# Tiles turned by DMA transfers instead of TensorE products, with loads, gate products and the last group's norms moved

## The edit

Turning is done by DMA transfers with transposition, issued from ScalarE's queue, SBUF to SBUF, 256 KB each: 32 for s_aT and 64 for s_cT. The identity, the turning products, the PSUM bank that they used and the copies out of it are gone; p comes already turned from the host. The ring of normed tiles has three buffers instead of two, the ring of PSUM banks eight instead of seven. The first projection weights are issued after the first tile's norm, s_wv and s_dmask later. Ten gate products instead of eight are made in the last steps of the dilated attention, and four weight slots instead of two are loaded ahead of them. x of group 0 and the seventh slot are loaded after y. For the last group the norms c are made in the ple of the group ahead and turned into s_mxT, the second half of down finishes one tile after another, and the last additions are on VectorE instead of GpSimd.

```diff
-FILL = {52: (1,), 53: (0, 1), 54: (0, 1), 55: (0, 1), 56: (0,)}
+FILL = {51: (1,), 52: (0, 1), 53: (0, 1), 54: (0, 1), 55: (0, 1), 56: (0,)}
+N_EARLY = 5
...
-                    an = [sb(phf, f"an{i}", [128, D], BF16) for i in range(2)]
+                    an = [sb(phf, f"an{i}", [128, D], BF16) for i in range(3)]
...
# SyncE: order of loads
-            e.dma_start(out=identb[:], in_=identb_d[:, :]).then_inc(ident_in.up(("ident",), by=16), 16)
...
-                if m == 3:
+                if m == 10:
                     e.dma_start(out=dmask[:], in_=dmask_d[:, :]).then_inc(dmask_in.up(("dmask",), by=16), 16)
...
-                    load_slot(0)
-                    load_slot(1)
+                    for l in range(4):
+                        load_slot(l)
                 if dc == N_DIL + DLAG - 2:
                     w.wait_ge("dprojV", N_DIL - 1)
                     w.wait_ge("g0_end")
-                    load_slot(2)
-                    load_slot(3)
                     load_a(0)
                     load_slot(4)
                     load_slot(5)
-                    load_x(0)
-                    load_slot(6)
...
             load_y(0)
+            load_x(0)
+            load_slot(6)
...
# GpSimd
-            e.dma_start(out=wqk[0][:], in_=wN_d[0].rearrange("p (k n) -> p k n", k=8)).then_inc(wqk_in[0].up(("wqk", 0), by=16), 16)
...
                 norm_rstd(t)
-                if t == 1:
+                if t == 0:
+                    e.dma_start(out=wqk[0][:], in_=wN_d[0].rearrange("p (k n) -> p k n", k=8)).then_inc(wqk_in[0].up(("wqk", 0), by=16), 16)
+                if t == 3:
                     e.dma_start(out=wv[:], in_=wNV_d.rearrange("p (k n) -> p k n", k=8)).then_inc(wv_in.up(("wv",), by=16), 16)
...
-                w.wait_ge("ptr", g - 1)
-                e.dma_start(out=pb[:], in_=p_d[g * 512:(g + 1) * 512, :].rearrange("(t p) n -> p t n", p=128)).then_inc(
-                    pb_in.up(("pb", g), by=16), 16)
+                w.wait_ge("pp_end", g - 2)
+                e.dma_start(out=pT[g % 2][:], in_=p_d[:, g * 512:(g + 1) * 512].rearrange("(k p) s -> p k s", p=128)).then_inc(
+                    pT_in[g % 2].up(("pT", g), by=16), 16)
...
-                    for hf in range(2):
+                    for hf in range(2 if g < NG - 1 else 0):
                         w.wait_ge("mm_p", g, tt, hf)
...
# TensorE
-                    if m < 8:
-                        if i < 2:
-                            proj("kq"[i], m, 2)
-                    elif m < N_NA:
+                    if 8 <= m < N_NA:
                         proj("kkqq"[i], m, i % 2)
                     if 1 <= m < 9:
                         proj_v(m - 1, i)
-                    if m < 7:
-                        transpose_norm(4 * (m + 1) + i)
+                    if m < 8 and i in (1, 2):
+                        proj("kq"[i - 1], m, 2)
...
-                for c in range(4, 8):
+                for c in range(N_EARLY, 8):
                     gate(0, c)
...
-                    if 2 <= c <= 5:
-                        transposes("ctr", "c", g - 1, c - 2)
-                    if c == 6:
-                        p_transposes(g - 1)
...
+                    steps = [(i, tt) for i in range(4) for tt in range(4)]
+                    if g == NG - 1 and hf:
+                        steps = [(i, tt) for tt in range(4) for i in range(4)]
+                    for i, tt in steps:
...
# ScalarE
+            def turn_norm(t):
+                w.wait_ge("an", t)
+                e.dma_start(out=aT[:, :, t * 128:(t + 1) * 128], in_=an[anr.held(t)][:], transpose=True).then_inc(
+                    aT_in[t % 3].up(("aT", t), ("free", "an", t), by=16), 16)
...
             for t in range(6):
                 norm_square(t)
-                if t >= 2 and t % 2 == 1:
-                    norm_out(t - 2)
+                if t >= 2:
+                    turn_norm(t - 2)
...
                     if m < 7:
-                        if i % 2:
-                            norm_out(4 * (m + 1) + i)
+                        turn_norm(4 * (m + 1) + i)
                         norm_square(4 * (m + 1) + i + 2)
...
-            def evac(key, kind, g, tt):
-                w.wait_ge(key, g, tt)
-                if kind == "c":
+            def turn(kind, g, tt):
+                i = cnr.held(kind, g, tt)
+                w.wait_ge("cn", kind, g, tt)
+                dst = cT
+                if kind == "c" and g == NG - 1:
+                    dst = mxT
+                    w.wait_ge("wo_end", g)
+                elif kind == "c":
                     w.wait_ge("ple_end", g - 1)
                 else:
                     w.wait_ge("up_end", g)
-                e.copy(out=cT[:, :, tt * 128:(tt + 1) * 128], in_=ptr_b.rearrange("p (c j) -> p c j", c=8)).then_inc(
-                    act_done.up(("cT", kind, g, tt), ("free", "psT", key, g, tt)), 1)
+                e.dma_start(out=dst[:, :, tt * 128:(tt + 1) * 128], in_=cn[i][:], transpose=True).then_inc(
+                    cT_in[i].up(("cT", kind, g, tt), ("free", "cn", kind, g, tt), by=16), 16)
...
                     if g > 0 and 2 <= c <= 5:
-                        evac("ctr", "c", g - 1, c - 2)
-                    if g > 0 and c == 6:
-                        p_evac(g - 1)
+                        turn("c", g - 1, c - 2)
...
                     if g > 0:
-                        evac("etr", "e", g - 1, tt)
+                        turn("e", g - 1, tt)
                     square("c", 0, g, tt, ("h1", g, tt))
...
+                    if g == NG - 2 and tt < 4:
+                        turn("c", g + 1, tt)
                     if tt > 0:
                         square("f", 2, g, tt - 1, ("h3", g, tt - 1))
...
                 for tt in range(4):
                     square("e", 1, g, tt, ("h2", g, tt))
+                    if g == NG - 1:
+                        turn("e", g, tt)
...
# VectorE
+                        if g == NG - 1:
+                            hs = hh[g % 2][:, tt, hf * 512:(hf + 1) * 512]
+                            w.wait_ge("mm_p", g, tt, hf)
+                            e.tensor_tensor(out=hs, in0=hs, in1=mm_[i][:], op=ALU.add).then_inc(
+                                dve_done.up(("h3", g, tt, hf), ("free", "mm", "p", g, tt, hf)), 1)
+                    if g == NG - 2:
+                        normed("c", 0, g + 1, tt)
                     if tt > 0:
                         final(g, tt - 1)
```

## The program it belongs to

```python
a = rms_norm(h, g_mix)
qa, ka, va, qd, kd, vd, gate_na, gate_dil = split(a @ w_in)
y_na  = merge(neighborhood_attention(qa, ka, va, rpb))          # 8 heads of 64
y_dil = merge(dilated_attention(rotary(qd), rotary(kd), vd))    # 12 heads of 64
mixed = sigmoid(gate_na) * (y_na @ w_branch_na) + sigmoid(gate_dil) * (y_dil @ w_branch_dil)
h = h + mixed @ w_out
c = rms_norm(h, g_mlp)
h = h + square(relu(c @ w_up)) @ w_down
e = rms_norm(h, g_ple)
h = h + sigmoid(e @ w_ple_gate) * (p @ w_ple_proj)
return rms_norm(h, g_final)
```

## Baseline

| what | before |
|---|---|
| median of 3 runs, us | 2380.53 (2374.22 to 2390.51) |
| the profiled execution's own time, us | 2385.25 |
| its span, slowest core (core 4), us | 2384.2 |
| spans of the eight cores, us | 2350.7 to 2384.2 |
| granted TensorE clock, mean of a core | 0.964 to 0.971 |
| TensorE busy, us | 2131.1 (89%) |
| TensorE busy in 0 to 100 us | 50.3 |
| TensorE busy in 800 to 1180 us | 345.0 |
| TensorE busy in 1200 to 1220 us | 19.9 |
| TensorE busy, granted clock in 2200 to 2240 us | 23.1, 0.74 |
| first product of a projection starts at, us | 34.2 |
| turning products of s_an (L841): busy, idle before | 21.9, 28.4 |
| DMA share in 0 to 100 us | 0.52 to 0.71 |
| DMA share in the groups | 0.39 to 0.75 |
| a tile of x, 512 KB: issue to landing, median us | 4.6 |
| a weight slot, 1024 KB: issue to landing, median us | 6.0 |
| eight products 128x512 in the groups, us | about 1.7 |
| product of ple: sigmoid, multiplication, norm of a tile, us | 0.60, 0.69, 1.28 |

### Its profile

How to read it: one execution, slowest core, us unless ns; L and a number is a source line. 1 busy time by engine, 2 the same in 40 slices (tenths; PEclk the granted TensorE clock), 3 DMA queues, 4 the chain that set the end, 5 groups by cost and what they waited for, 6 DMA issues and landing times.

```text
span 2384.2 us, 37547 instructions; the slowest of 8 cores (2350.7 to 2384.2 us)
## 1 busy us (share of the span) xinstructions
PE 2131.1 (89%) x12806; PEld 1070.2 (45%) x13040; DVE 1032.8 (43%) x1470; ACT 893.9 (37%) x1424; POOL 678.3 (28%) x681
## 2 busy tenths in 40 slices
PE   3788787688879869999999999999999999999796
PEld 1344444355545534444444444444444444444343
DVE  3567777355764624315315314323423423423423
ACT  3466886143445452304304314313313313322312
POOL 3352334653574233004104104203203202302103
PEclk9999999899999979999999999999999999999898
DMA  6637898588677556533742743643553553553250
GB/s 176 194 115 194 195 211 172 130 160 162 132 154 159 132 181 236 177 146 133 234 159 110 237 166 124 208 183 140 182 207 141 160 212 127 169 187 141 97 168 36
DMA packets 90441, 390.20 MB, mean 164 GB/s; under 512 B 9488, under 2 KB 36112, under 8 KB 61456
## 3 DMA queue, kind: packets, MB, share of 16 engines
q1 hardware_dynamic: 82000, 350.55, 44.0%
q0 software_dynamic: 8256, 37.23, 11.4%
HBM read 370.44 MB, written 67.11 MB: 184 GB/s over the span
## 4 chain that ended last, share of the span: by engine, by line
PE 75%; DMA 8%; issue 5%; DVE 4%; POOL 3%; ACT 3%; SPq 2%; DVEq 0%; ACTq 0%; POOLq 0%
PE bank L1117 19%; PE bank L1129 18%; PE bank L1143 5%; PE bank L1155 4%; PE bank L1079 4%; PE bank L1074 4%; PE bank L944 3%; PE bank L854 3%; PE bank L930 3%; DMA s_cs<-cs_keep 3%; PE bank L1087 2%; DMA y_keep<-s_yst 2%; DMA s_xb<-x 2%; PE bank L909 1%; PE bank L864 1%
## 5 line engine op out<-in xcount | busy, mean ns | idle before, releaser
L1117 PE MATMUL bank<-s_cT,s_slot 128*128 128x512 bf16 x2007 | 442.5, 380 | 2.3 <-issue 0.2
L1129 PE MATMUL bank<-s_slot,s_uT 128*128 128x512 bf16 x2001 | 440.9, 379 | 2.5
L1117 PEld LDWEIGHTS bank<-s_cT,s_slot 128*128 128x128 bf16 x2048 | 200.8, 98 | 242.7 <-issue 2.2
L1129 PEld LDWEIGHTS bank<-s_slot,s_uT 128*128 128x128 bf16 x2048 | 200.4, 98 | 241.6
L787 POOL TENSOR_SCALAR s_stat<-s_stat 128x1 f32<-128x1 f32 x96 | 26.9, 280 | 958.7 <-ACT s_junk L1337 955.4
L1629 DVE TENSOR_TENSOR s_uT<-s_sg 128x512 bf16<-128x512 f32 x256 | 177.3, 693 | 276.9 <-ACT s_sg L1373 276.9
L1337 ACT ACTIVATE s_junk<-s_hh 128x1024 bf16<-128x1024 f32 x96 | 101.3, 1056 | 485.5 <-DVE s_hh L1607 453.1
L1607 DVE TENSOR_TENSOR s_hh<-bank,s_hh 128x512 f32<-128x512 f32 x128 | 88.4, 690 | 435.6 <-PE bank L1129 384.0
L1373 ACT ACTIVATE s_sg<-bank 128x512 f32<-128x512 f32 x256 | 152.8, 597 | 299.5 <-PE bank L1117 297.8
L710 POOL TENSOR_TENSOR s_AB<-s_t 128x512 bf16<-128x512 f32 x96 | 169.3, 1784 | 165.0 <-DVE s_t L1514 125.7
L930 PE MATMUL bank<-s_aT,s_wdl 128*128 128x512 bf16 x723 | 183.6, 399 | 27.3 <-DVE s_t L1514 16.2
(11 more groups left out here) (108 smaller groups left out, 2707.6 us busy)
## 6 DMA issues: line engine op xcount, KB each, us to landing
s_slot<-wSb SPq DMA_DIRECT2D x192, 1024.0 KB, 6.0
wSb<-wS POOLq DMA_DIRECT2D x24, 1024.0 KB, 13.2
s_cs<-cs_keep SPq DMA_DIRECT2D x48, 512.0 KB, 5.6
s_xb<-x SPq DMA_DIRECT2D x32, 512.0 KB, 4.6
s_hh<-x SPq DMA_DIRECT2D x8, 2048.0 KB, 21.1
out<-s_hh SPq DMA_DIRECT2D x32, 512.0 KB, 9.9
s_bias<-rpbx SPq DMA_DIRECT2D x8, 1472.0 KB, 12.8
aT_keep<-s_aT SPq DMA_DIRECT2D x8, 1024.0 KB, 8.6
```

Source lines behind the costliest of these rows:

```text
L1117: m = e.matmul(bk[:, :], lhsT=wu[:, fc % 4, kc, :], rhs=cT[:, kc, :], start=(kc == 0), stop=(kc == 7))
L1129: m = e.matmul(bks[tt][:, :], lhsT=uT[:, fc, tt * 128:(tt + 1) * 128], rhs=wd[:, k, :], start=(fc == 0), stop=(fc == 31))
```

## Measured

New time over old: 0.9847, so faster.

| | before | after |
|---|---|---|
| median, us | 2380.62 (4 runs) | 2344.55 (4 runs) |
| lowest to highest, us | 2374.22 to 2390.51 | 2342.34 to 2346.86 |
| profiled execution: own time, span of the slowest core | 2385.25, 2384.2 | 2342.34, 2341.3 |
| ratio after to before | | 0.9847, 95% interval 0.9825 to 0.987 |

The change makes the kernel faster by 1.5%, 36 us. 2318 us were forecast, in a range of 2288 to 2356.

A forecast was written before the change was run, and what follows sets the result against it. In the last half TensorE bounds the kernel, busy 19.9 of every 20 us; in the first 100 us it is half idle, awaiting x. Gains 38 + 17 + 10 + 7 + 3 = 75 us, less 13, give 2318 us, range 2288 to 2356.

The forecast's parts named there:

- the turning products inside the groups: Full stage of the eight groups: removing these products from TensorE gives back 38 us outright.
- late ones and a slower start: Deduction of 13 us: 96 more 256 KB transfers beside queues 40 to 75% busy, some late, and a slower start.
- The hole ahead of the last group: TensorE's wait from 2210.7 to 2232.6 us: shrinks to the last tile's work, about 15 us back plus 2 for the clock.
- the clock stays up: Behind the wait ahead of the last group: TensorE's clock is not lowered, 2 us more gained.
- The tail: Last down projection and ple: turns vanish behind products, 8 us, plus 2 for additions moved to VectorE.
- the additions on VectorE: End of the kernel: moving additions to VectorE gains 2 us.
- The start: Beginning of the kernel: 21.9 us of turning products hide largely behind loading x, so only 3 us gained.
- The entry to the groups: Where groups begin: s_aTg wait mostly goes, two 1.7 us products move into earlier holes, s_yg wait stays; 7 us gained.

## Review

### Why the forecast of 2318 us was right in its direction and too low by 27 us

**The main cause of the gain: TensorE does less in the stage that it bounds.** The forecast was that the turning products inside the groups come off the time outright. They did: with 63 batches of eight products put back where they had stood the kernel took 2373.08 us instead of 2344.55 (ratio to the kernel before 0.998 instead of 0.9847), and the stage of the groups grew by 29.2 us, from 1425.4 to 1454.6. No late transfer in the full groups took that back, though the forecast had set 13 us aside for late ones and a slower start; TensorE never waited for an s_cT there.

**The size of this term was wrong: 38 us forecast, 29 us measured.** The forecast took TensorE's busy time of the turning lines. A batch costs 29.2 / 63 = 0.463 us of the stream, and in the kernel before the next product starts 0.45 us after a batch does (1128.45 to 1128.90 us), while the batch's span reads 0.61 to 0.65 us in the profile, since the last of eight pipelined products ends after the next ones have begun. The step that failed was to read a small batch's span as its cost.

**The hole ahead of the last group: 17 us forecast, about 7 measured.** The forecast was that only the last tile's sigmoid, product, norm and transfer, 6.6 us, would be left of 21.9 us, and that 2 us more would come back since the clock stays up. The last transfer landed 3.2 us after its issue began (2198.81 to 2202.00), within the 4 us estimated for it. But 14.8 us were left, for the step treated the four tiles as if they kept pace with TensorE. They ran in a chain over three engines at 8.7 us a tile against TensorE's 4.3: ScalarE turns the tile, then squares the one ahead, GpSimd takes the power, VectorE makes the final norm, the products and this norm. Exchanging square and turn cut the step to 6.6 us and the hole to 11.1 us, which shows the order to be one of the causes; what is left in the chain was read from the trace and not tried. The clock did not stay up either: it was at 0.50, the lower of its two levels, from 2200 to 2205 us behind the hole after, as it was from 2220 to 2230 us before.

**The tail: 10 us forecast, 11.5 measured.** With down finishing tile after tile, ple follows down at once (the products of down from 2311.83 us, ple at 2313.99), and the 8.6 us of turns between the last product of down and the first of ple are gone. The end behind the last gate product of ple became 2.9 us shorter; that this is the additions on VectorE, for which 2 us were forecast, was not tried alone.

**The start: 3 us of gain forecast, 4.8 us of loss measured.** That is the median of the cores; on the slowest ones of the two profiled executions the loss was 15.2 us. Two effects of opposite sign hid here. With the new order of the loads and a third buffer for normed tiles, but TensorE turning, the neighbourhood attention ended at 420.9 us, 8.3 us earlier than before. Turning by DMA moved it to 434.0 us, so the transfers cost 13.1 us there, and the whole kernel is faster with the start turned on TensorE, 2335.94 us instead of 2344.55. Three more kernels with the start unchanged ended that stage at 438.2 to 442.1 us, so this cost may be larger than 13.1 us, and the 8.3 us, read from one execution of each kernel, are uncertain by about as much. In that stage TensorE was half idle, so its relief was worth little, while the DMA engines were at a share of 0.52 to 0.71 before and at 0.94 to 1.10 after in the first 100 us. The forecast saw the loaded queues and set 13 us aside for late transfers and a slower start together. The late ones cost nothing and the turning in the start cost about all of it, so that the sum of the two came near is luck. Replacing the 32 turned transfers by plain copies of the same bytes gave 2333.03 us, so it is transposing that costs. One turned transfer took 1.70 us of the sixteen engines against 1.31 us, and 1.25 us against 0.60 us of ScalarE's time to issue. Which of the two costs the stage its time stays open: ScalarE stood at single issues for 9.26 and 12.83 us, but the square behind the longer one waited for its tile of x last. The Trainium skill, Advanced Engine Details and Errata, section X-Bar Transpose (TRN2), calls transposing DMAs as fast as regular ones; in this case's start they were not, 1.70 us against 1.31 us.

**The entry to the groups: 7 us forecast, 4.6 measured.** The forecast was that the wait for s_aTg, the turned tiles of group 0, goes and that for s_yg, its attention outputs, stays. The first wait did go, and the first output projection followed the dilated attention after 32.9 instead of 44.2 us. But x of group 0, 2 MB, now came after y, and a wait of 7.0 us for the next group's s_aTg appeared in the stage behind. With x loaded ahead of y again that wait was gone and the one for s_yg was 18.5 us instead of 8.8, with 96.6 us instead of 95.8 us from the last product of the dilated attention to the first of up. Over this way the change gained 100.4 - 95.8 = 4.6 us, the five batches removed there (about 2.3 us) among them.

**Where the forecast gain went.** Of 36 us in the groups' stage, 29.2 are products, 7.1 the smaller hole and about 8.6 the turns of the tail, less 8.2 us for the moved wait (that stage took 1417.2 us with x ahead again, against 1425.4). The sum is 36.7 against 36.0 measured. That these 36 us equal the 36 us of the whole kernel is chance. The forecast was 75 - 13 = 62 us; the stages, as medians of the cores, give 51.6 us. Too much was forecast for the products (9 us), the hole (10 us) and the entry (5 us, with its batches counted once); too little for the tail (1.5 us), the start with its deduction (10 us of loss against 4.8) and the dilated attention (6.2 us that were not forecast and lie within the scatter between executions). The rest, from 51.6 to 36 us, is not in any stage's median: the slowest core lost more in the start than the median one, and the two profiled executions lie 6.8 us further apart than the medians of the executions.

### What to carry to other kernels

Take work off the engine that bounds the stage, and only there: the same change was worth 29 us where TensorE was full and cost 13 us where TensorE was half idle and the DMA engines were not. To price products that leave a full pipelined stream, use the distance from one batch's start to the next's, not the span of a small batch. When work is moved into a loop ahead, add up the chain through all in-order engines for one turn of the loop and compare it with the bounding engine's time for it; here each tile took 8.7 us against TensorE's 4.3, and a hole of 14.8 us was left. And where the metric is the slowest core, look at the spread of a stage over the cores beside its median: the start ended between 420.4 and 435.0 us before and between 424.1 and 447.5 us after.

### What the runs showed of the hardware that I had not expected

- The issue of a transposing DMA took 1.25 us on ScalarE's queue at the least in the changed kernel, and 9.26 and 12.83 us in the start, where the DMA share was 0.97 and 1.10; a plain one took 0.60 us, and up to 5.28 us. In one of these cases ScalarE's next square had stood for 10.96 us when the issues were done (34.76 us).
- VectorE's norm of a tile took 1.28 us alone and 1.98 us beside GpSimd's additions, and two of these took GpSimd 3.47 us instead of 2.49. The Trainium skill, Advanced Engine Details and Errata, section Mode Summary, says that VectorE's second SBUF port is shared with GpSimd, and that GpSimd's instructions and those of VectorE that use both ports interfere or block each other. These rows would fit that, but no run here shows whether this norm uses both ports, and none took the additions away.
- TensorE's granted clock was at its lower level, 1.2 GHz (0.50 from 2200 to 2205 us), when it restarted behind a hole of 14.8 us: the first 31 products of the last group took 8.33 us, where 30 x 0.216 + 0.38 = 6.9 us would be expected from the full stream, in which a product starts every 0.216 us and has a span of 0.38.
